# Norm sums and LayerNorm's shift on GpSimd, and the merge's gate products three units ahead, in a two-layer decoder trunk

### What does this kernel compute?

```python
def layer(x, prev_conv, prev_pool, prev_ffn, pos0, ...):
    b, t, _ = x.shape
    h = rmsnorm(x, norm1_g)
    z = h @ w_in                                   # D -> 5D, D = 1024
...
    a = za * jax.nn.sigmoid(zg)
    a, new_conv = causal_dwconv(a, prev_conv, conv_dw)      # width 31
    a = layernorm(a + conv_b, ln_g, ln_b)
    a = jax.nn.silu(a) @ w_conv_out
    p, new_pool = multiscale_pool(zp, prev_pool, pos0)      # windows 2, 4, 8, 16
    p = jnp.einsum("btgc,gcd->btgd", p.reshape(b, t, N_POOL_GROUPS, POOL_GC), w_pool)
    p = p.reshape(b, t, D_POOL) * pool_scale
    m = jax.nn.sigmoid(gate_a) * a + jax.nn.sigmoid(gate_b) * p
    x = x + m @ w_out
    h2 = rmsnorm(x, norm2_g)
    up = h2 @ w_up                                 # D -> 2F, F = 2816
    up, new_ffn = causal_dwconv(up, prev_ffn, ffn_dw)       # width 3
    v, g = up[..., :D_FF], up[..., D_FF:]
    x = x + (jax.nn.gelu(g) * v) @ w_down
    return x, new_conv, new_pool, new_ffn
```

### What was edited?

- Norm sums: for the first two tiles (not for the first norm of a group's first layer), GpSimd adds the squares of chunks 0 to 5 in float32 (`add_squares`) and writes the total as bf16; TensorE sums that total and chunks 6 and 7.
- LayerNorm sums: for the second tile, GpSimd adds chunks 0 to 6 of values and of squares (`add_ln`), and TensorE makes four matmuls (`ln_added`). ScalarE squares the second tile's chunks right behind the convolution's evictions.
- LayerNorm's shift (`+ lnB`) goes from VectorE to GpSimd (`shift_before`); GpSimd does all these jobs between its weight loads. The hooks of the plan are new.
- Merge: TensorE's `ga` matmuls of unit u come before the `wco` matmuls of unit u - 3. The loops of ScalarE and VectorE over the merge's units are as before.
- Copies and final norms: one more of the four groups of shifted copies goes to SyncE's queue, one gate comes ahead of ScalarE's copies, the final norm of the first group's last tile is done inside the next group, and that of the last group's second tile is cut in other parts.

The variance is made in place in `lnA`, and buffers `lsum` and `nacc` are new.

```diff
@@ -96,7 +96,7 @@
 SIGS = ("const zsq za zg cv zp wp gb wco ga wo ls uv ug dn "
...
@@ -345,31 +348,39 @@
-LN_PLAN = {2: ((0, 8, 5, 6, 1), (7, 2, 12, 14, 1)),
-           3: ((0, 8, 5, 6, 1), (7, 1, 16, 17, 1), (18, 2, 23, 25, 2))}
-def ab_hook(G, t):
-    return LN_PLAN[G.nt][t.idx][2]
-def square_hook(G, t, c):
-    return LN_PLAN[G.nt][t.idx][0] + c // LN_PLAN[G.nt][t.idx][1]
+LN_PLAN = {2: ((5, 7, (8, 9, 10, 11, 12, 13, 14, 15)), (7, 7, (16, 17, 18, 18, 19, 20, 20, 21))),
+           3: ((5, 7, (8, 9, 12, 13, 14, 15, 18, 19)), (7, 7, (20, 21, 22, 23, 24, 25, 26, 27)),
+               (17, 19, (28, 28, 29, 29, 30, 30, 31, 31)))}
+LADD = 7
+def moments_hook(G, t):
+    return LN_PLAN[G.nt][t.idx][0]
+def root_hook(G, t):
+    return LN_PLAN[G.nt][t.idx][1]
+def square_hook(c):
+    return 12 + c // 2
+NADD = 6
+def added(kind, G, l, t):
+    return t.idx < 2 and not (kind == "n1" and l == 0)
 def applied(G, h):
-    done = 0
-    for t in G.tiles:
-        first, rate = LN_PLAN[G.nt][t.idx][3:]
-        n = rate * max(0, h - first + 1)
-        if G.nt == 2 and h >= NCH * G.nt:
-            n += h - NCH * G.nt + 1
-        done += min(NCH, n)
-    return done
+    return sum(u <= h for t in G.tiles for u in LN_PLAN[G.nt][t.idx][2])
...
@@ -407,16 +418,22 @@
     def norm_sum(kind, G, l, c, t):
         i = (kind, G.idx, l, t.idx, c)
+        first = NADD - 1 if added(kind, G, l, t) else 0
+        if c < first:
+            return
         if kind == "n1" and l == 0 and G.idx > 0:
             b = bk[("ahead", t.idx)] = take(i) if c == 0 else bk[("ahead", t.idx)]
         else:
             b = 6 + t.idx % 2
-            if c == 0 and b in freed:
+            if c == first and b in freed:
                 pe.wait_ge(*freed[b])
-        pe.wait_ge(S["sq"], i)
+        if added(kind, G, l, t) and c == NADD - 1:
+            pe.wait_ge(S["na"], i)
+        else:
+            pe.wait_ge(S["sq"], i)
         nc.tensor.matmul(K.bank[b][:, 0:t.n], lhsT=K.onesD[:, :], rhs=K.sq[sq_slot(K, i)][:, 0:t.n],
-                         start=(c == 0), stop=(c == NCH - 1)).then_inc(S["zsq"].hit(i), 1)
+                         start=(c == first), stop=(c == NCH - 1)).then_inc(S["zsq"].hit(i), 1)
         freed[b] = (S["sd"], (kind, G.idx, l, t.idx))
     def weight(*tag):
@@ -515,6 +532,22 @@
                                  start=(c == 0), stop=(c == NCH - 1)).then_inc(S["ls"].hit(i), 1)
                 freed[6] = freed[7] = (S["lvar"], (g, l, t.idx))
+            def ln_added(t):
+                i = (g, l, t.idx, NCH - 1)
+                pe.wait_ge(*freed[6])
+                pe.wait_ge(*freed[7])
+                pe.wait_ge(S["cs"], (g, l, NCH - 1, t.idx))
+                pe.wait_ge(S["la"], (g, l, t.idx, LADD - 1, 0))
+                nc.tensor.matmul(K.bank[6][:, 0:t.n], lhsT=K.onesD[:, :], rhs=K.lsum[0][:, 0:t.n], start=True, stop=False)
+                nc.tensor.matmul(K.bank[6][:, 0:t.n], lhsT=K.onesD[:, :], rhs=K.cs[:, NCH - 1, t.lo:t.lo + t.n], start=False, stop=True)
+                pe.wait_ge(S["la"], (g, l, t.idx, LADD - 1, 1))
+                pe.wait_ge(S["lsq"], i)
+                nc.tensor.matmul(K.bank[7][:, 0:t.n], lhsT=K.onesD[:, :], rhs=K.lsum[1][:, 0:t.n], start=True, stop=False)
+                nc.tensor.matmul(K.bank[7][:, 0:t.n], lhsT=K.onesD[:, :], rhs=K.sq[sq_slot(K, ("ln",) + i)][:, 0:t.n],
+                                 start=False, stop=True).then_inc(S["ls"].hit(i), 1)
+                freed[6] = freed[7] = (S["lvar"], (g, l, t.idx))
             for c in range(2, NCH):
                 q, p = c // 2, 7 - c
                 wa, wg, wz = weight("za", g, l, q), weight("zg", g, l, q), weight("zp", g, l, 3 - q)
@@ -555,26 +588,32 @@
                     conv(7)
                 if u == 4:
                     ln_sum(7, t0)
-                for t2 in G.tiles[1:]:
+                if u == 6:
+                    ln_added(G.tiles[1])
+                for t2 in G.tiles[2:]:
                     for c in range(NCH):
-                        if u == square_hook(G, t2, c) + 1:
+                        if u == square_hook(c) + 1:
                             ln_sum(c, t2)
-            for u, (d, t) in enumerate(merge_units(G), len(mix_units(G))):
-                i = (g, l, d, t.idx)
-                wg, wc = weight("ga", g, l, d // 2), weight("wco", g, l, d // 2)
-                b = take(("ga",) + i)
-                dense(b, wg, d % 2, K.h, t, "ga", i)
-                freed[b] = (S["sgc"], i)
-                b = take(("wco",) + i)
-                pe.wait_ge(S["cso"], (g, l, t.idx, NCH - 1))
-                dense(b, wc, d % 2, K.cs, t, "wco", i)
-                freed[b] = (S["gam"], i)
-                for t2 in G.tiles[1:]:
-                    for c in range(NCH):
-                        if u == square_hook(G, t2, c) + 1:
-                            ln_sum(c, t2)
+            merge = merge_units(G)
+            for u in range(len(merge) + 3):
+                if u < len(merge):
+                    d, t = merge[u]
+                    i = (g, l, d, t.idx)
+                    wg = weight("ga", g, l, d // 2)
+                    b = take(("ga",) + i)
+                    dense(b, wg, d % 2, K.h, t, "ga", i)
+                    freed[b] = (S["sgc"], i)
+                if u >= 3:
+                    d, t = merge[u - 3]
+                    i = (g, l, d, t.idx)
+                    wc = weight("wco", g, l, d // 2)
+                    b = take(("wco",) + i)
+                    pe.wait_ge(S["cso"], (g, l, t.idx, NCH - 1))
+                    dense(b, wc, d % 2, K.cs, t, "wco", i)
+                    freed[b] = (S["gam"], i)
             for d, t in by_tile(G):
                 i = (g, l, d, t.idx)
                 wo = weight("wo", g, l, d // 2)
@@ -583,7 +622,7 @@
                 dense(b, wo, d % 2, K.pm, t, "wo", i)
                 freed[b] = (S["xo"], i)
-                while len(pend) > (0 if t.idx < 2 else 3):
+                while len(pend) > (3 if t.idx > 1 else pend[0][3] == NADD - 1 if pend else 0):
                     norm_sum(*pend.pop(0))
                 pend.append(("n2", G, l, d, t))
@@ -646,7 +685,10 @@
                     w = weight("dn", g, l, d // 2, kc // 8)
                     ins = nc.tensor.matmul(K.bank[b][:, 0:t.n], lhsT=w[:, kc % 8, 128 * (d % 2):128 * (d % 2 + 1)],
                                            rhs=K.act[:, kc, t.lo:t.lo + t.n], start=(kc == 0), stop=(kc == NF - 1))
-                    while kc == 8 and pend and t.idx < 2:
+                    while kc in (8, 16) and pend and t.idx < 2 and (kc == 16 or pend[0][3] != NADD - 1):
+                        norm_sum(*pend.pop(0))
+                    while kc == 8 and pend and (kind, t.idx, d) == ("fin", 2, 5):
                         norm_sum(*pend.pop(0))
                 ins.then_inc(S["dn"].hit(i), 1)
...
@@ -681,16 +723,19 @@
     nc, act, S, bk = K.nc, K.act_e, K.s, K.bk
     sqs, sgs, accs, accgs, gls, rss = [], [], [], [], [], []
-    def square(key, src, n, sig):
+    def square(key, src, n, sig, early=False):
         i = len(sqs)
         if i >= 3:
             act.wait_ge(*sqs[i - 3])
         bk[("sq", key)] = i % 3
         nc.scalar.activation(out=K.sq[i % 3][:, 0:n], in_=src, func=AF.Square).then_inc(S[sig].hit(key[1:] if sig == "lsq" else key), 1)
-        sqs.append((S["ls"], key[1:]) if sig == "lsq" else (S["zsq"], key))
+        if sig == "lsq" and key[3] == 1 and key[4] < LADD:
+            sqs.append((S["la"], key[1:] + (1,)))
+            return
+        sqs.append((S["ls"], key[1:]) if sig == "lsq" else (S["na" if early else "zsq"], key))
     def square_x(kind, G, l, c, t):
-        square((kind, G.idx, l, t.idx, c), K.x[:, c, t.lo:t.lo + t.n], t.n, "sq")
+        square((kind, G.idx, l, t.idx, c), K.x[:, c, t.lo:t.lo + t.n], t.n, "sq", added(kind, G, l, t) and c < NADD - 1)
     def root(kind, G, l, t):
...
@@ -754,7 +799,8 @@
                     act.wait_ge(S["cv"], i)
                     nc.scalar.activation(out=K.cs[:, c, t.lo:t.lo + t.n], in_=K.bank[bk.get(("cv",) + i, 0)][:, 0:t.n], func=AF.Identity,
                                          bias=K.vecs[:, c, V_CB + l:V_CB + l + 1]).then_inc(S["cs"].hit(i), 1)
-                square_c(c, t0)
+                for t in G.tiles[:2]:
+                    square_c(c, t)
             def square_c(c, t):
...
@@ -779,13 +825,15 @@
                 if t not in second_tiles(G, l):
                     for p in (7, 6):
                         pooled(p, t)
+            second = second_tiles(G, l)
+            gate("zg", "a", "sga", "glu", (g, l, 1, second[0].idx), second[0].n)
             act.wait_ge(S["fha"], (g, l, 0))
             if G.has_s:
                 act.wait_ge(S["fsa"], (g, l, 0))
             act.wait_ge(S["glu"], (g, l, 0, G.end))
-            shifted(nc.scalar, S["rina"], (g, l), K, G, 0, (2, 3))
-            for t in second_tiles(G, l):
+            shifted(nc.scalar, S["rina"], (g, l), K, G, 0, (3,))
```

(130 more changed lines are left out.)

2 lines of the change are left out of this document (1 added, 1 removed).

### What did one profiled run look like?

One profiled execution on the slowest core, in us unless ns is written; L12 is line 12 of the kernel. 1 busy time (PEld: TensorE's weight loads), 2 busy tenths in 40 slices (PEclk: granted clock), 3 DMA queues, 4 the chain that ended last, 5 costly groups with the idle time before them and its releaser, 6 DMA issues.

```text
span 2232.4 us, 39811 instructions; the slowest of 8 cores (2221.3 to 2232.4 us)
## 1 busy us (share of the span) xinstructions
PE 2101.2 (94%) x13440; PEld 1020.0 (46%) x13440; DVE 1267.6 (57%) x2360; ACT 899.3 (40%) x1775; POOL 392.0 (18%) x529
## 2 busy tenths in 40 slices
PE   5998999999998999998998899999989979999997
PEld 2343444444443444444554445555545534455553
DVE  3545477723635487734653648785156455588823
ACT  3235255512235255532335425553133362365511
POOL 1000024410000024410000003442000000044410
PEclk9998999999998999999999999999999989999998
DMA  7743434434643444455885334333377533333334
GB/s 148 179 100 64 76 66 82 78 69 98 164 101 57 76 76 76 74 144 99 205 194 125 69 59 76 58 59 76 70 152 161 126 57 58 57 58 64 67 72 98
DMA packets 81318, 211.44 MB, mean 95 GB/s; under 512 B 16256, under 2 KB 31360, under 8 KB 80768
## 3 DMA queue, kind: packets, MB, share of 16 engines
q0 software_dynamic: 38880, 133.71, 34.0%
q1 hardware_dynamic: 36352, 64.03, 11.0%
q10 hardware_dynamic: 5888, 11.16, 1.7%
HBM read 284.79 MB, written 16.78 MB: 135 GB/s over the span
## 4 chain that ended last, share of the span: by engine, by line
PE 83%; DVE 5%; ACT 4%; issue 4%; DMA 2%; ACTq 1%; DVEq 0%; SPq 0%; POOL 0%; POOLq 0%
PE bank L600 30%; PE bank L429 29%; PE bank L647 14%; PE bank L500 6%; PE bank L460 2%; PE bank L418 2%; ACT sg L720 1%; DMA shift<-aext 1%; ACTq L676 1%; DVE wsum L1189 1%; PE bank L514 1%; DVE sg L1212 1%; DVE f L1189 1%; ACT sq L689 1%; ACT L833 1%
## 5 line engine op out<-in xcount | busy, mean ns | idle before, releaser
L600 PE MATMUL bank<-h,wslot 128*128 128x512 bf16 x2816 | 616.1, 379 | 3.9 <-DVE x L1231 2.7
L429 PE MATMUL bank<-h,wslot 128*128 128x510 bf16 (+1 forms) x2992 | 602.6, 355 | 17.0 <-DVE aext L1026 7.9
L600 PEld LDWEIGHTS bank<-h,wslot 128*128 128x128 bf16 x2816 | 271.3, 98 | 327.1 <-issue 5.8
L429 PEld LDWEIGHTS bank<-h,wslot 128*128 128x128 bf16 x2992 | 274.6, 99 | 319.0 <-issue 52.7
L1255 DVE SCALAR_TENSOR_TENSOR accg<-bank,fw,accg 128x510 f32<-128x510 f32 (+1 forms) x440 | 293.7, 667 | 102.1 <-ACT accg L901 102.0
L647 PE MATMUL bank<-act,wslot 128*128 128x510 bf16 (+1 forms) x1760 | 336.8, 348 | 0.0
L1340 POOL TENSOR_TENSOR act<-acc,gl 128x510 bf16<-128x510 f32 (+1 forms) x220 | 246.1, 1119 | 397.7 <-ACT gl L883 350.2
L1255 DVE SCALAR_TENSOR_TENSOR acc<-bank,fw,acc 128x510 f32<-128x510 f32 (+1 forms) x440 | 292.6, 665 | 11.8 <-ACT acc L901 11.4
L720 ACT ACTIVATE sg<-bank 128x510 f32<-128x510 f32 (+1 forms) x240 | 126.0, 532 | 315.7 <-PE bank L429 211.6
L689 ACT ACTIVATE sq<-x 128x510 bf16<-128x510 f32 (+1 forms) x184 | 99.8, 560 | 361.9 <-DVE x L1277 259.4
L647 PEld LDWEIGHTS bank<-act,wslot 128*128 128x128 bf16 x1760 | 160.7, 98 | 159.7
(11 more groups left out here) (93 smaller groups left out, 1590.0 us busy)
## 6 DMA issues: line engine op xcount, KB each, us to landing
wslot<-w_up POOLq DMA_DIRECT2D x88, 512.0 KB, 6.4
wslot<-w_in POOLq DMA_DIRECT2D x80, 512.0 KB, 7.1
shift<-aext SPq DMA_DIRECT2D x240, 105.1 KB, 3.1
wslot<-w_down POOLq DMA_DIRECT2D x32, 512.0 KB, 6.4
shift<-aext SPq DMA_DIRECT2D x240, 65.6 KB, 2.8
wslot<-w_conv_out POOLq DMA_DIRECT2D x16, 512.0 KB, 7.4
wslot<-w_out POOLq DMA_DIRECT2D x16, 512.0 KB, 7.2
wslot<-w_down POOLq DMA_DIRECT2D x16, 384.0 KB, 8.9
```

The source lines that it names most:

```text
L429: ins = nc.tensor.matmul(K.bank[b][:, 0:t.n], lhsT=w[:, kc, 128 * cc:128 * (cc + 1)], rhs=src[:, kc, t.lo:t.lo + t.n], start=(kc == 0), st ...
L600: return nc.tensor.matmul(K.bank[b][:, 0:2 + t.n if one else 10 * NWIN], lhsT=w[:, kc, 128 * cc:128 * (cc + 1)], rhs=rhs, start=(kc == 0), ...
```

### How fast was the old version?

| | before |
|---|---|
| time, median of 3 runs | 2235.05 us (2234.34 to 2354.9) |
| the profiled execution's own time | 2233.48 us |
| its span in the trace, slowest core | 2232.4 us |
| spans of the 8 cores | 2221.3 to 2232.4 us |
| granted TensorE clock of the cores | 0.978 to 0.982 |
| TensorE busy | 2101.2 us (94%), 13440 matmuls |
| VectorE busy | 1267.6 us (57%), 2360 instructions |
| ScalarE busy | 899.3 us (40%), 1775 instructions |
| GpSimd busy | 392.0 us (18%), 529 instructions |
| share of the chain that ended last | TensorE 83%, VectorE 5%, ScalarE 4% |

### Did it help?

Slower: a run takes 5.6% more time than it did.

| | before | after |
|---|---|---|
| time, median (lowest to highest) | 2234.7 us (2233.8 to 2354.9) | 2360.66 us (2350.59 to 2400.07) |
| ratio, 95% interval | | 1.0557 (1.0507 to 1.0607) |
| matmuls | 13440 | 13312 |
| TensorE busy, core 3 | 2094.8 us | 2115.8 us |
| GpSimd busy, core 3 | 392.0 us | 647.1 us |

The kernel became 5.6% slower.

A forecast was written before the change was run, and what follows sets the result against it. The prediction took TensorE, busy 94% of the span, to bound the kernel. Its terms: 2235 - 28 - 25 - 8 + 122 - 20 + 25 = 2301 us; it predicted 2300 us, range 2240 to 2350.

The forecast's parts named there:

- a loop in the merge: Merge: gate matmuls of p+4 need the bank gate p+1 frees, behind unit p's swish and product; 122 us of waiting added.
- the waits for squares: Ahead of LayerNorm sums TensorE waited 32.4 us in 8; squares made earlier should mostly remove this, 25 us off.
- slow matmuls: In the merge, gaps near 5 us again have slow matmuls behind them; 25 us added.
- The waiting of the loop: Merge: 28 us of waiting per layer in the first group, 33 in the second, 122 us in all.
- 128 matmuls: TensorE, per group and layer: 48 LayerNorm-sum and 80 tile-norm matmuls removed, 28 us off in all.
- copies and norms: Copies and final norms in their new order may give 8 us.
- VectorE and GpSimd have room: Claim that these two engines have room for the change; no size of its own in the sum.
- the waits in the merges: TensorE in the merges: 122 us of new waiting, less 20 for old product waits, slow matmuls behind them and lesser ones.
- The way to the other side: Merge: ScalarE and VectorE run far ahead, loop closes in two or three units only; 2195 us; faster by over 2%: 0.12.

### Why the prediction had the way right and the size wrong

The forecast was a time of 2300 us (2240 to 2350), slower by a loop in the merge; 2360.66 us was measured, 126 us more than before where 65 were forecast. The mechanism was right. The steps that failed are two terms of the sum: 25 us to be won from the waits for squares, which won nothing, and 25 us for slow matmuls, which were 50.

**The main cause, shown.** After the change the gate matmuls of merge unit p+4 need the PSUM bank that ScalarE's gate p+1 frees. That gate stands in ScalarE's in-order queue behind the swish of unit p, which waits, over VectorE's merge and scale and GpSimd's shift, for the product of unit p; and TensorE now issues that product right ahead of the gate matmuls of p+4. So no two of these steps overlap, and a unit took 11.06 us where TensorE's 16 matmuls take 3.44 at the full clock. The four merges grew from 263.6 to 417.6 us, while the span grew by 129.3. When ScalarE alone was changed, to make the next two gates ahead of the swish, the merges fell to 270.2 us, and the time to 0.9915 of before (0.9882 to 0.9949), with all the rest of the change in place.

**Two parts of the change feed the loss.** The new order on TensorE closes the loop, and the new plan of LayerNorm work sets how often it turns. Put into the kernel before, whose last swishes stand behind merge unit 2 in the first group, the new order alone cost 68 us in the merges (2305.52 us in all). The rest of the change with the old order cost 64 us there (2267.54 us): the second tile's first product waited 12.47 us for the last swish, now behind unit 5. Together they cost 154, somewhat more than the 132 of the two apart. With the one edit on ScalarE all but 7 us of it went.

**The waiting of the loop: right.** The prediction walked through the units and came to 28 us of waits per layer in the first group and 33 in the second, 122 in all. Summed from the timeline, core 3's waits in the merges are 29.5, 29.5, 32.0 and 32.0 us: 123. It had a unit at 8.4 us with one swish and 9.8 with two; in the first merge they took 11.06 and 12.01, and the difference is the slow clock: the waits in them, 5.09 and 6.45 us, are what 8.4 and 9.8 leave beside 3.5 us of matmuls (4.9 and 6.3).

**The slow matmuls behind the waits: mis-sized.** The forecast added 25 us for them. The merges grew by 154 us and their waits by 104 (123 less the 19 of before); the rest, 50 us, is the same matmuls at a lower clock: TensorE's busy time in the four merges went from 245.0 to 294.6 us. The price could have been read from the kernel before: behind its wait of 4.93 us, eight matmuls took 3.56 us instead of 1.88, and the next eight were slow too (2.83 on the slowest core, 2.28 on core 3). That is 2.1 to 2.6 us for a long wait. After the change 24 waits of more than 3 us stood in the merges, so this price makes 50 to 63 us, and 50 were paid. The granted clock in the first merge went from 0.95 to 0.82. The Trainium skill's page "TensorE: Matmul & The Clock Gate" says in its part on the clock gate that the array's clock is set by how busy it has been; the trace agrees, with 3.56 us for eight matmuls behind a wait of 5 us and 1.88 for the same eight in an unbroken run.

**The waits for squares: nothing was won.** 28 us for 128 matmuls, 25 for waits for squares, and 8 for copies and norms, 61 us in all, were to come off; outside the merges the span lost 25 us on core 3 (154 less 129.3). With the two gates ahead of the swishes, and all the rest as changed, it lost 33 in the mean of the eight cores, so the figure is good to some 8 us. The matmuls gave what was forecast: `wo` and the down projection got 17 us shorter, about what their 80 removed matmuls cost (80 x 0.219 = 17.5), and the mix 11, about the cost of its 48 (10.5). So the waits gave nothing: those for squares in the mixes fell from 32.8 us to 3.0, but waits for gates, of which there were none, came to 30.5, and TensorE's idle time in the four mixes went from 34.7 to 36.5 us. The wait changed its name. In the longest of them ScalarE made the square late because it stood at a swish, and now it is the next gate that is late for the same reason. The trace of the second group's first mix, before:

```profile
1223.15 1.28 ACT L846 ACT_TABLE_LOAD   x1 [2.53 <-DVE wsum L1192]
1224.44 0.81 ACT L846 ACTIVATE cs<-wsum,vecs 128x510 bf16<-128x510 f32 x1
...
1226.10 0.28 PE L514 MATMUL bank<-sq,onesD 128*128 128x152 bf16 x1 [5.67 <-ACT sq L689]
```

and after:

```profile
1271.99 2.62 POOL L1445 TENSOR_TENSOR wsum<-wsum,lnB 128x510 f32<-128x510 f32 x2 [4.93 <-DVE wsum L1243]
1273.64 1.28 ACT L896 ACT_TABLE_LOAD   x1 [3.04 <-POOL wsum L1445]
1274.93 0.81 ACT L896 ACTIVATE cs<-wsum,vecs 128x510 bf16<-128x510 f32 x1
1275.65 0.57 ACT L765 ACTIVATE sg<-bank 128x510 f32<-128x510 f32 x1
...
1276.37 1.17 PE L446 MATMUL bank<-h,wslot 128*128 128x152 bf16 x8 [4.96 <-ACT sg L765]
```

The table load and the swish stand ahead of what TensorE needs in both; the wait for a square of 5.67 us has become one for a gate of 4.96. The slower shift makes about half of these waits: with the shift back on VectorE the waits for gates in the mixes were 16.0 us instead of 30.5, TensorE's idle time there 20.7 instead of 36.5, and the four mixes took 194.6 us, against 214.6 after and 225.8 before. The prediction's remark that VectorE and GpSimd have room was true of busy time and beside the point: the shift lies in a chain that ScalarE's queue waits for, so its latency counts.

**The sum.** Core 3's span grew by 129 us where the forecast's sum has 66 (2301 less 2235). Of the 63 us between them, 25 are the slow matmuls, 25 the waits for squares, 2 the waits in the merges, and 11 the copies, final norms and all else (8 forecast, 3 lost). All four err to the same side, so none hid another.

**The way to the other side** (the engines run ahead, and the loop closes in two or three units only; 2195 us) did not come: there were six waits for gates in each merge of the first group and eight in each of the second, one for each unit with a swish behind it, and they ended with the last of them.

**Not settled:** the copies' and final norms' new order was not run by itself. Outside mix, merge, `wo` and down projection the span changed by 3 us, less than cores of one execution differ there, so of the 8 us forecast for it nothing can be seen, and what it brought stays open. Nor was the new plan parted from the slower shift with the old order on TensorE.

### What carries over to other kernels?

When work is issued further ahead on one engine, follow the buffer that it takes back to the instruction that frees it, through the in-order queue that this instruction stands in. If something ahead of it in that queue waits for what was just moved behind, the look-ahead has become a loop, and its turn is the sum of all its links. Cut it by reordering the queue that holds the release (here two gates ahead of the swish gave back 147 us in the merges), not by taking time off a link (the faster shift gave 18).

A wait named after one instruction is not removed by removing that instruction. Look at what its engine was doing before it, since the next in line inherits the wait: here 32.8 us of waits for squares became 3.0, and 30.5 for gates.

### What did the runs show of the hardware?

TensorE lost more than the waits. In the merge after the change eight 510-column matmuls took 1.88 us behind a wait of 1.72 us, 2.98 behind one of 3.34, and 3.56 behind those of 5.09 and 6.44; the eight behind the latter two still took 2.22 and 2.62. The granted clock of that merge, 0.82, is a mean of its two levels (2.4 and 1.2 GHz). The length of the wait does not settle the price alone: in the kernel with two gates ahead, 3.56 us stood behind a wait of 3.19.

```profile
210.09 1.88 PE L446 MATMUL bank<-h,wslot 128*128 128x510 bf16 x8 [1.72 <-ACT sg L765]
215.31 2.98 PE L446 MATMUL bank<-cs,wslot 128*128 128x510 bf16 x8 [3.34 <-ACT sg L765]
239.15 2.22 PE L446 MATMUL bank<-cs,wslot 128*128 128x510 bf16 x8
```

A shift of 128x510 float32 took 0.69 us on VectorE; on GpSimd the median of the 64 on core 3 was 1.26 us, from 1.08 to 1.58. The Trainium skill's page "GPSIMD Engine Reference", section "Engine selection", gives about twice VectorE's time for an operation with two inputs; the trace comes near it, with 1.8 times by the medians (1.26 / 0.69).
